# Loading and transposing x and ctx ahead of the modulation weights' use, and modulating in place in SBUF

### What does this kernel compute?

```python
s_c, s_cc = silu(c), silu(c_ctx)
mod   = s_c  @ w_mod[l] + b_mod[l]        # w_mod[l]: 1024 x 6144
mod_c = s_cc @ w_mod[l] + b_mod[l]
sh1, sc1, g1, sh2, sc2, g2 = split(mod, 6)
csh1, csc1, cg1, csh2, csc2, cg2 = split(mod_c, 6)
h_l = x   * (1.0 + sc1)  + sh1
h_c = ctx * (1.0 + csc1) + csh1
# layer 0: even_mixer(h_l, h_c, w_in_even, ...), whose first step is h @ w_in_even
```

### What was edited?

ctx and x are loaded straight after the small inputs, ahead of ScalarE's work on c. TensorE transposes the six tiles first (stage_a), then multiplies the four chunks, in three PSUM banks in turn instead of four. ScalarE and DVE move the transposed tiles to HT unmodulated, 512 columns (four groups) at a time. When the coefficients are there, each engine modulates its four groups in place in HT: one operation for the 256 ctx columns and one for the 512 x columns of each group. The first projection waits for all 16 of these.

```diff
@@ -226,7 +226,7 @@
         ROWS_ALL = [rows_done(NE - 2, 0), rows_done(NE - 1, 1)]
 
         LAYER0 = dict(cT=12, cTa=12, cTd=12, chosen=1, down_free=NE + 2, down_loaded0=8 * NE, down_loaded1=8 * NE, gexp=1, gmax=1,
-                      h2_stored=16 * NT, h2=NT, hTa=NT, slot_rows=2, table=1, y_scaled=NT, lnf_moved=NT, lnf_done=NT, hxA=NE, hxB=NH, hxT=NE, hxTa=NE, hxTd=NH, ix=NE, iy=NE, tokens=1, lg_out=NT, lg=NT, mix_used=NT, mix=NT, ranks=1,
+                      h2_stored=16 * NT, h2=NT, hTa=NT + 2 * KT, slot_rows=2, table=1, y_scaled=NT, lnf_moved=NT, lnf_done=NT, hxA=NE, hxB=NH, hxT=NE, hxTa=NE, hxTd=NH, ix=NE, iy=NE, tokens=1, lg_out=NT, lg=NT, mix_used=NT, mix=NT, ranks=1,
                       routed=1, rowsf=64, rows=128, rw_loaded=32, sgA=NE, sgB=NH, texp=1, top2=1,
                       up1=NH, up_free=NE + 2, up_loaded0=16 * NE, up_loaded1=16 * NE, wo_loaded=96, xTa=NE, xTd=NH,
                       xT=NT, x_new=NT, xgT=NE, xg0=ROWS_ALL[0], xg1=ROWS_ALL[1], y_all=1, y_a=NE, y_d=NH, y_stored0=ROWS_ALL[0],
@@ -496,10 +496,13 @@
                     last = tr(PB[:, bank, P * c:P * (c + 1)], MODR[:, 12 * l + c, :], ident)
                 last.then_inc(S("mod_T"), 1)
 
-            for u in range(FIRST):
-                pe.wait_ge(S(f"wmod_loaded{u}"), 16)
-                mod_rows(3 + u, 0, WM[u]).then_inc(S("first_used"), 1)
-            pe.wait_ge(S("mod_added"), FIRST)
+            def first_mod():
+                for u in range(FIRST):
+                    pe.wait_ge(S(f"wmod_loaded{u}"), 16)
+                    if u == 3:
+                        pe.wait_ge(S("mod_added"), 1)
+                    mod_rows(4 + u % 3, 0, WM[u]).then_inc(S("first_used"), 1)
+                pe.wait_ge(S("mod_added"), FIRST)
 
             def stage_a(l):
 
@@ -939,8 +942,10 @@
                 overflow(pe, l, over_block)
 
 
+            stage_a(0)
+            first_mod()
             mod_columns(0, 4)
-            stage_a(0)
+            pe.wait_ge(S("hTa"), NT + 2 * KT)
             even()
             for name in ("up_free", "down_free"):
                 pe.nop(nofuse=True).then_inc(S(name), 1)
@@ -977,17 +982,15 @@
             act.dma_start(SUBG[:, :], A["diff_subln_g"][0].rearrange("(p o) -> p o", o=1)).then_inc(S("small_loaded"), 16)
             act.dma_start(LMV[:, :, :].rearrange("p a n -> p (a n)"), A["diff_lam"][0].rearrange("a n -> (a n)").partition_broadcast(P)).then_inc(S("small_loaded"), 16)
 
+            act.dma_start(X[:, 0:NCT, :], A["ctx"][0].rearrange("(t p) d -> p t d", p=P)).then_inc(S("ctx_loaded"), 16)
+            for t, half, col in PIECES:
+                act.dma_start(X[half, t, :], cols(A["x"][0], col, half)).then_inc(S("x_loaded"), 16)
             act.wait_ge(S("c_T"), 1)
             fn(SC[:, :, 0:2], PB[:, 7, 0:2 * KT].rearrange("p (m k) -> p k m", m=2), ACT.Silu).then_inc(S("silu_c"), 1)
             fn(LNT[:, :, :], PB[:, 7, 2 * KT:4 * KT].rearrange("p (a k) -> p a k", a=2), ACT.Copy).then_inc(S("silu_c"), 1)
             act.wait_ge(S("lam_dots"), 1)
             fn(LAM[:, 0:2], LAM[:, 0:2], ACT.Exp).then_inc(S("lam_exp"), 1)
-            act.wait_ge(S("wmod_loaded1"), 16)
-            act.dma_start(X[:, 0:NCT, :], A["ctx"][0].rearrange("(t p) d -> p t d", p=P)).then_inc(S("ctx_loaded"), 16)
-            for t, half, col in PIECES:
-                act.dma_start(X[half, t, :], cols(A["x"][0], col, half)).then_inc(S("x_loaded"), 16)
             act.dma_start(TAB[:, 0, :, :, :], A["rope"]).then_inc(S("rope_loaded"), 16)
-            act.wait_ge(S("mod_ready"), 1)
 
             def rows_f(l):
 
@@ -1271,7 +1274,13 @@
                 overflow(act, l, over_block)
 
             for n in range(NT):
-                modulate(0, n)
+                act.wait_ge(S("xT"), n + 1)
+                fn(HT[:, 0:4, P * n:P * (n + 1)], PB[:, 2 * (n % 2), :].rearrange("p (k n) -> p k n", k=4), ACT.Copy).then_inc(S("hTa"), 1)
+            act.wait_ge(S("mod_ready"), 1)
+            act.wait_ge(S("hTa"), NT)
+            for at, m in ((slice(0, CTX), 1), (slice(CTX, NTOK), 0)):
+                for k in range(4):
+                    fn(HT[:, k, at], HT[:, k, at], ACT.Identity, bias=MT[:, 0, m, k:k + 1], scale=MT[:, 0, m, 8 + k:9 + k]).then_inc(S("hTa"), 1)
             def half(ph, body):
                 with act.Fori(0, ph.iters) as i:
                     body(i)
@@ -1451,9 +1460,12 @@
             def add_mod(g, bank):
                 return v.tensor_tensor(MODR[:, ds(g, 1), :], MODR[:, ds(g, 1), :], PB[:, bank, 0:P].unsqueeze(1), ALU.add)
 
+            for n in range(NT):
+                ve.wait_ge(S("xT"), n + 1)
+                v.tensor_copy(HT[:, 4:8, P * n:P * (n + 1)], PB[:, 2 * (n % 2) + 1, :].rearrange("p (k n) -> p k n", k=4)).then_inc(S("hTd"), 1)
             for u in range(FIRST):
                 ve.wait_ge(S("first_used"), u + 1)
-                add_mod(u, 3 + u).then_inc(S("mod_added"), 1)
+                add_mod(u, 4 + u % 3).then_inc(S("mod_added"), 1)
 
             def mod_columns(l, bank):
 
@@ -1463,13 +1475,10 @@
 
             mod_columns(0, 4).then_inc(S("mod_ready"), 1)
             ve.wait_ge(S("mod_ready"), 1)
-            for n in range(NT):
-                m = m_of(n)
-                ve.wait_ge(S("xT"), n + 1)
+            ve.wait_ge(S("hTd"), NT)
+            for at, m in ((slice(0, CTX), 1), (slice(CTX, NTOK), 0)):
                 for k in range(4, KT):
-                    last = v.tensor_scalar(HT[:, k, P * n:P * (n + 1)], PB[:, 2 * (n % 2) + 1, P * (k - 4):P * (k - 3)],
-                                           MT[:, 0, m, 8 + k:9 + k], MT[:, 0, m, k:k + 1], ALU.mult, ALU.add)
-                last.then_inc(S("hTd"), 1)
+                    v.tensor_scalar(HT[:, k, at], HT[:, k, at], MT[:, 0, m, 8 + k:9 + k], MT[:, 0, m, k:k + 1], ALU.mult, ALU.add).then_inc(S("hTa"), 1)
 
             def next_columns():
```

### What did one profiled run look like?

One profiled execution on the slowest core, in us unless ns is written; L12 is line 12 of the kernel. 1 busy time (PEld: TensorE's weight loads), 2 busy tenths in 40 slices (PEclk: granted clock), 3 DMA queues, 4 the chain that ended last, 5 costly groups with the idle time before them and its releaser, 6 DMA issues.

```text
span 2306.7 us, 35706 instructions
## 1 busy us (share of the span) xinstructions
PE 1949.1 (84%) x13741; PEld 1070.6 (46%) x13741; DVE 661.3 (29%) x1659; ACT 473.4 (21%) x1187; POOL 304.1 (13%) x445
## 2 busy tenths in 40 slices
PE   4799999979759989999955999999947999999990
PEld 3466666754433333333323777677533333333330
DVE  2244457746650000000026122112472000000005
ACT  2122226530001111111115233223101111111111
POOL 0000002100011212222112001000002222222111
PEclk8999999999869999999986999999968999999995
DMA  9466620061239999999962121131344999999983
GB/s 279 133 210 217 233 92 19 2 205 81 93 112 401 422 419 420 418 417 416 415 234 70 35 57 36 32 107 64 141 164 169 407 418 421 416 415 414 411 348 112
DMA packets 155763, 546.31 MB, mean 237 GB/s; under 512 B 26289, under 2 KB 65129, under 8 KB 137889
## 3 DMA queue, kind: packets, MB, share of 16 engines
q1 hardware_dynamic: 135456, 494.29, 55.0%
q0 software_dynamic: 14352, 26.89, 3.5%
q10 hardware_dynamic: 5872, 24.00, 3.0%
HBM read 537.93 MB, written 32.49 MB: 247 GB/s over the span
## 4 chain that ended last, share of the span: by engine, by line
PE 56%; DMA 31%; DVE 7%; issue 3%; ACT 2%; SPq 1%; POOL 1%; POOLq 0%; ACTq 0%; DVEq 0%
DMA BIG<-in_w 24%; PE PB L824 13%; PE PB L762 6%; PE PB L537 5%; DMA ROWS<-in_w_mod 4%; PE PB L722 4%; PE PB L847 3%; PE PB L683 3%; PE PB L711 3%; PE PB L714 2%; PE PB L490 2%; PE PB L832 2%; PE PB L581 2%; PE PB L563 2%; DMA BIG<-in_w_mod 2%
## 5 line engine op out<-in xcount | busy, mean ns | idle before, releaser
L824 PE MATMUL PB<-BIG,HT 128*64 128x512 f32 x2048 | 455.1, 597 | 45.7 <-DMA BIG<-in_w 45.7
L824 PEld LDWEIGHTS PB<-BIG,HT 128*64 128x64 f32 x2048 | 142.5, 137 | 317.5 <-issue 262.7
L847 PE MATMUL PB<-BIG,HT 128*64 128x512 f32 x1024 | 233.8, 598 | 27.3 <-DVE HT L1864 26.0
L537 PE MATMUL PB<-BIG,HT 128*128 128x384 f32 (+1 forms) x768 | 195.4, 408 | 5.6 <-ACT BIG L1066 3.9
L1858 DVE TENSOR_TENSOR HT<-HT,PB 128x256 f32<-128x256 f32 x64 | 27.0, 421 | 522.2 <-ACT HT L1192 522.2
L537 PEld LDWEIGHTS PB<-BIG,HT 128*128 128x128 f32 x768 | 122.5, 191 | 63.2 <-ACT BIG L1066 4.0
L847 PEld LDWEIGHTS PB<-BIG,HT 128*64 128x64 f32 x1024 | 73.9, 136 | 151.7 <-issue 147.7
L832 PE MATMUL PB<-BIG,HT 128*32 128x256 f32 x2176 | 124.5, 381 | 0.0
L1192 ACT ACTIVATE HT<-PB 128x256 f32<-128x256 f32 x64 | 24.6, 384 | 459.3 <-PE PB L824 459.3
L1641 DVE CUSTOM_DVE_ANT_0 BIG<-PB,BIG 128x512 f32<-128x512 f32 x64 | 44.3, 692 | 248.7 <-PE PB L661 246.8
L1352 POOL DMA_INDIRECT HT<-h_rows,IX x98 | 102.0, 1041 | 66.7 <-POOL IX L1349 52.1
(11 more groups left out here) (240 smaller groups left out, 2397.3 us busy)
## 6 DMA issues: line engine op xcount, KB each, us to landing
BIG<-in_w SPq DMA_DIRECT2D x192, 2048.0 KB, 19.4
ROWS<-in_w_mod SPq DMA_DIRECT2D x20, 2048.0 KB, 8.4
BIG<-in_w_in_odd SPq DMA_DIRECT2D x24, 512.0 KB, 5.8
OO<-expert_rows ACTq DMA_DIRECT2D x10, 1024.0 KB, 5.3
BIG<-in_w_mod SPq DMA_DIRECT2D x4, 2048.0 KB, 18.1
BIG<-in_w_in_even SPq DMA_DIRECT2D x12, 512.0 KB, 8.3
ROWS<-mod_rows SPq DMA_DIRECT2D x12, 512.0 KB, 7.5
h_rows<-OO ACTq DMA_DIRECT2D x10, 512.0 KB, 2.6
```

Of the source, the lines that this page charges most:

```text
L537: last = mm(PB[:, 6 + g % 2, 0:width], HT[:, k, P * t:P * (t + 1)], w[:, k, 0:width], start=k == 0, stop=k == KT - 1)
L824: last = mm(PB[CA * h:CA * (h + 1), 2 * u, :], XTA[u][:, at:at + CA], W13[u][:, :, k, 256 * h:256 * (h + 1)], start=k == 0, stop=k == KT - 1)
L847: last = mm(PB[CA * h:CA * (h + 1), 6, :], HTA[u][:, at:at + CA], W2[u][:, f, 512 * h:512 * (h + 1)], start=f == 0, stop=f == 3)
```

### What were the times without the change?

| what | value |
| --- | --- |
| time, median of 3 (lowest to highest) | 2312.22 us (2311.88 to 2314.72) |
| profiled execution's own time | 2308.62 us |
| its span | 2306.7 us |
| mean granted TensorE clock | 0.942 |
| TensorE busy | 1949.1 us, 84% of the span |
| DVE busy | 661.3 us, 29% |
| ScalarE busy | 473.4 us, 21% |
| read from and written to HBM | 537.93 MB, 32.49 MB |
| chain of waits, share by engine | TensorE 56%, DMA 31%, DVE 7%, issue 3%, ScalarE 2% |

### Did it help?

Run time stayed within half a per cent, up by 0.31%.

| | kernel before | changed kernel |
| --- | --- | --- |
| median, 20 runs each (lowest to highest) | 2311.99 us (2305.29 to 2314.75) | 2319.16 us (2313.29 to 2322.41) |
| ratio, 95% interval | | 1.0031 (1.0024 to 1.0037) |
| profiled execution's own time | 2308.62 us | 2320.43 us |
| its span | 2306.7 us | 2318.7 us |
| mean granted TensorE clock | 0.942 | 0.941 |

The changed kernel is 7.2 us slower.

What follows compares the result with a forecast made beforehand. The first 56 us were taken as bound by arrival of data; moving the first projection from 55.7 to 51.3 us gains 4.4 us, put at 5 in all with a little more likely, giving 2307.2 us, from 2301.5 to 2312.0.

Steps and rivals of the forecast that it cites:

- the last chunk where it was: Last w_mod chunk, before the first projection: its timing unchanged, so coefficients stand at about 46.2 us and HT at about 50.1.
- The slower way that the prediction named: All four w_mod chunks queue behind x's transposes; x at 33 us, first projection near 59, about 2315.5 us; slower: chance 0.08.
- the prediction's own 6.8 us: First projection's weights: issued at 44.46 us, half of their 3.1 MB at 295 GB/s from 46 on, landing at about 51.3.
- a stretch from which w_mod's end could come forward: End of the w_mod loads, at only 211 GB/s: x loads now run under the chunks, so a little more gain is likely.
- Taking the transposes out of the tail: Serial piece before the first projection: only modulation stays, 3.9 us on ScalarE in place of 8.5.
- the price of plain copies: ScalarE's modulation: four operations at 384 ns and four at 598 ns, 3.9 us in all.
- The next wait: Before the first projection: its weights may end last, landing at about 51.3 us, so the gain is 4.4 us.
- a busier TensorE works faster on the chunks: Last w_mod chunk, which took 3.64 us: TensorE comes to it busier, so a little more than 4.4 us gain is likely.
- a shift of the first projection is a shift of the end: After the first projection: one chain of projections and loads, each released by the one before, carries its shift to the end.

### Why was the prediction wrong?

The forecast was 2307.2 us, from 2301.5 to 2312.0, with a 0.53 chance of a kernel faster by over 0.2%. Measured were 2319.16 us against 2311.99 us, a ratio of 1.0031 (1.0024 to 1.0037): slower.

**The main cause.** TensorE took its matmuls in the order in which they are written, and the change put all four w_mod chunks behind the transposes of x. x landed at 39.5 us. TensorE idled 10.9 us for it, transposed until 46, and then spent 7.2 us on the four chunks, of which two could have been worked on at 28.7 us and a third at 36.7; the last chunk's work ended at 54.0 us in place of 44.4. With only the order mended, that is with chunks 0 to 2 worked on ahead of the x tiles, it ended at 47.1 us and the kernel took 2312.3 us, 6.8 us less than the changed kernel and the same as before (ratio 1.0005, 0.9996 to 1.0015). Of the 6.9 us by which the chunk's work ended earlier, 5.2 are chunk work out of the way and 2.6 the x tiles' transposes, which ran at a granted clock of 0.99 in place of 0.56, with no long idle wait ahead of them; they began 0.7 us later. The Trainium skill, "TensorE: Matmul & The Clock Gate", section "Step-by-step: what each phase is for", says that matmuls stay in program order and only weight loads are pulled ahead; the trace agrees, with 10.9 us of waiting that no chunk's matmul filled.

**The step that failed.** The sum left "the last chunk where it was", with the coefficients at about 46.2 us. They stood at 55.3, 9.1 us later. That step took for granted that x would be there early, because it was issued at 10 us instead of 20; no row gave its landing. The slower way that the prediction named was this very mechanism, with x at 33 us and a kernel of 2315.5 us. It came within 0.4 us of the end of the last chunk's work (53.6 forecast, 54.0 measured), but by luck: x came 6.5 us later than supposed, and the four chunks took 7.2 us and not 4 x 3.64 = 14.6. Its first projection near 59 left out the wait for the weights, which by the prediction's own 6.8 us would have ended at 60.4; it started at 62.1. The chance of 0.08 was far too low for a case whose one condition had not been looked at, and the range ended at 2312.0, below the time of the case itself.

**The row that was misread.** From 28 to 40 us the DMA engines of the kernel before had a busy share of 1.02 and moved only 211 GB/s. The prediction read this as a stretch from which w_mod's end could come forward. What the runs show points to the rate of x: with w_mod's last three chunks held back, x and the rope table moved at 196 GB/s with the engines 0.90 busy, while w_mod alone moved at 377 GB/s. The early loads bring no chunk of w_mod forward; put alone into the kernel before, they made the last chunk land 2.5 us later and the kernel take 2315.6 us (1.0018, 1.0008 to 1.0028). Neither does making the loads late again help: with the order of the change kept, x landed at 42.6 us and the kernel took 2321.5 us. Read together, x and the last chunk mostly trade places: with early loads x landed at 39.5 us and the chunk at 43.2, with late ones the chunk at 40.7 and x at 42.6 (each in the kernel where TensorE waits for it).

**What was right, and the sizes.** Taking the transposes out of the tail works: from the end of the last chunk's work to the modulated HT it was 6.2 us, before 11.3. The forecast had 50.1 - 44.4 = 5.7; the modulation on ScalarE took 4.89 us, not 3.9. The sum had taken the price of plain copies (384 and 598 ns) for operations with a scale and a bias per partition, which took 584 to 800 ns each, partly overlapping. The next wait was named rightly, the weights of the first projection, but they needed 8.1 us from their issue (54.02 to 62.14) and not 6.8 (44.46 to 51.3). The forecast divided only the half that is waited for by the rate of all; from 55 to 62 us 282 GB/s moved 2.0 MB, more than that half's 1.6 MB, so the other half had a share. That a busier TensorE works faster on the chunks was right too: 7.2 us for four at a granted clock of 1.00 (46 to 54 us), where one had taken 3.64 at 0.50 (40 to 46 us in the kernel before). That a shift of the first projection is a shift of the end held only roughly: it started 6.4 us later (62.1 against 55.7), and the median rose by 7.2; with chunks 0 to 2 worked on ahead of the x tiles it started 0.9 us earlier, and no time was gained.

**What was missing.** The transposes that the change took away had run just ahead of the first projection. In their place TensorE had 7.1 us of idleness, the granted clock averaged 0.63 over the next 5 us, and the first 32 matmuls took 12.3 us instead of 10.6. That the idleness is why the clock was low is argued, not shown. The whole account to the third pair of projections (the 16 matmuls behind the first 32): 9.6 us later with the chunks, 5.1 us regained in the tail (11.3 - 6.2), 1.9 us for the weights (62.1 - 60.2), 1.7 us for the clock, together 8.1 us, which is what the trace shows (75.42 against 67.31). The median moved by 7.2 us.

**Why even the mended order gains nothing.** With chunks 0 to 2 worked on ahead of the x tiles, HT was ready at 53.4 us, 2.3 us earlier than before, and the weights released the first projection at 54.83, 0.9 us earlier; but its 32 matmuls took 13.4 us, with the granted clock at 0.50 from 55 to 60 us. By the third pair it was 1.9 us behind the kernel before: 2.7 us by the later end of the last chunk's work (47.1 against 44.4), 1.4 by the weights and 2.8 by the first 32 matmuls, less the 5.1 us of the shorter tail. Forty transposes that nobody reads, put into the wait, left the time at 2313.2 us (1.0004, 0.9995 to 1.0013), but the granted clock fell all the same, to 0.66 from 55 to 60 us. So what the clock withholds of the gain stays open. The mended order with late loads, which might let the last chunk land at 40.7 us again, was not run.

### What carries over to other kernels?

Before work is moved ahead of other work on one engine, look up when its input lands, and not when it is issued: an engine that works in order turns an early place in the program into a wait for everything behind it. Put work that waits for the later input behind work whose input is there. When DMA engines are busy at a low rate, find out which transfer is slow before you count the stretch as room: moving a slow transfer forward delays whatever shares the engines with it. And take the price of an operation from one with the same operands, not only of the same size.

### What did the hardware show that I had not expected?

- The rows of x and the rope table together moved at 196 GB/s with the DMA engines 0.90 busy and nothing of w_mod beside them; w_mod moved at 377 GB/s with the engines 1.01 busy in the same kernel. Which property of the loads costs the rate was not tried.
- x issued 10 us earlier landed 3.1 us earlier (39.5 against 42.6 us).
- On ScalarE a copy of 128x128 elements out of PSUM took 277 to 279 ns, an operation with a scale and a bias per partition on as many 438 to 555 ns (both in the kernel before).
- With TensorE busy for 4.5 us at full clock, ending 2.17 us before the first projection, the granted clock still averaged only 0.66 from 55 to 60 us. In the kernel before 1.7 us of idleness stood there and the clock stayed at 1.00 from 55 to 66 us. Why the one fell and the other did not stays open.
